# Recurrence before preparation in ScalarE's and VectorE's slots, and a later fetch of the samples' states, in a hybrid DeltaNet and mLSTM step

## The chip, the cores and the metric

The kernel runs on one core of one Trainium2 chip. The metric is the device time of one launch in microseconds. Before the change the median of three runs is 1997.52 us, from 1996.8 to 1998.51. All engines named here belong to that one core: TensorE (PE) multiplies, VectorE (DVE) and ScalarE (ACT) work elementwise, GpSimd (POOL) does the same more slowly, SyncE (SP) issues most of the transfers.

## The reference, cut to what matters

One decoder layer is computed for a prompt of 256 tokens and for 8 samples of 4 tokens, 288 tokens together. The part that the change touches is the gated DeltaNet mixer with its 8 heads of 128 by 128:

```python
c, new_gdn_conv = _causal_dwconv(g_qkv, gdn_conv_buf, gdn_conv_w)     # 4 taps
c = jax.nn.silu(c)
gq, gk, gv = jnp.split(c, [GDN_QK, 2 * GDN_QK], axis=-1)
gq = _l2norm(heads(gq, ...)) * (GDN_DK ** -0.5); gk = _l2norm(heads(gk, ...))
ut = jnp.eye(L) + a_strict                                            # unit triangular
u = triangular_solve(ut, v * beta[..., None]); w = triangular_solve(ut, k * (beta * jnp.exp(G))[..., None])
def step(S, xs):                                                      # over the chunks of a sequence
    v_new = uc - einsum('bhld,bhdv->bhlv', wc, S)
    o = einsum('bhld,bhdv->bhlv', qc * exp(Gc)[..., None], S) + einsum('bhij,bhjv->bhiv', qkc, v_new)
    S = S * exp(g_last)[..., None, None] + einsum('bhld,bhlv->bhdv', kc * exp(g_last[..., None] - Gc)[..., None], v_new)
    return S, o
go = _rmsnorm(go, gdn_norm_w) * jax.nn.silu(g_z)
```

Around it stand the input projection (2048 to 13 blocks of columns, the largest matrix product of the first half), an mLSTM mixer, a gated merge, an output projection and a convolutional feed-forward net.

## The kernel before

Every weight matrix product is done in three passes on TensorE: a weight block is split into a rounded upper part and a rest (ScalarE writes `w_hi`, VectorE subtracts and writes `w_lo`), and TensorE multiplies upper by upper, upper by rest and rest by upper. A block is four weight tiles of 128 by 128, so it takes 12 matmuls of 288 columns (lines 1718 to 1720).

The first stage of the program (`front`) is written out as 384 slots. In a slot TensorE first takes its small work for the mixers and then one block of the input projection. ScalarE and VectorE do the reverse: they first split the block for three slots later (ScalarE waits for TensorE to be done with the block of the slot before, because four blocks fit), VectorE copies out a finished column tile in every fourth slot, and then both take their small work for the mixers. That small work is written as lanes. A lane is a generator that yields the slot, counted from the lane's start, in which its next piece is due; in each slot the lanes are advanced in the order in which they stand in a list:

```python
def front(eng, each, lanes, lanes_first=False):
    for slot in range(SLOTS):
        ...
        each(slot)
        if not lanes_first:
            for lane in lanes:
                lane.upto(slot)
```

Each DeltaNet head has two lanes. `prepare(h)` does the convolution taps (`conv_out`), the sigmoid, the norms and the triangular inverse by doubling (`x_xt`, `p_sb`, levels 1 to 6), in slots 0 to 26 from its start. `scan(h)` is the recurrence over the two chunks of the prompt and over the samples, in slots 0 to 20 from its start. `PREP_AT` and `SCAN_AT` let `scan(h)` start in the same slot, 45 + 28h, as `prepare(h + 1)`. So for h from 0 to 6 a recurrence and the next head's preparation run together, 28 slots a head; `scan(7)` runs alone. Slots below are counted from this common start, slot 0. TensorE's list has the preparations before the recurrences; so have ScalarE's and VectorE's.

The pieces that matter, with their lines: on TensorE the product T0 (L1856, slot 0), the products that take its result `v_new` (L1861, L1862, slot 1), T1 from the residual `resid` (L1868, slot 5), the samples' product with their old state `S_sample` (L1873, slot 6), the sums of squares of q and k (L1781, slot 9) and the transposes of `x_xt` that open a level of the inverse (L1699; level 4 in slot 21). On ScalarE the first tap (L891, three instructions, slot 0), the fetch of `S_sample` (L955, slot 0, a DMA of ScalarE's queue), the copy of `v_new` (L957, slot 0), the last rows for the state output and their two DMAs (L896 to L900, slot 2). On VectorE the other taps (L1376, slots 0 to 2), the first state `S` (L1459, slot 1), `resid` (L1462, slot 3), the update of the samples' states (L1478, slot 19), the level's result `x_xt` (L1444; level 3 in slot 20) and the rest of the head's output `go_lo` (L1481, slot 20). On GpSimd the clamp ahead of the sigmoid (L677, from slot 3) and the squares (L685, from slot 7); GpSimd isn't tied to the slots.

Of the kernel before, what the change touches and what calls it, by code (L numbers as in the profile page):

```python
# [5 lines left out]
P = 128  # L6
F32 = mybir.dt.float32
F32R = mybir.dt.float32r
ACT = mybir.ActivationFunctionType
# [12 lines left out]
PREP_AT = [17 + 28 * h for h in range(8)]  # L22
SCAN_AT = [45 + 28 * h for h in range(8)]
MLSTM_AT = [274 + 14 * h for h in range(8)]
# [39 lines left out]
def build(nc, a, o):  # L64
# [10 lines left out]
    H = a["state_gdn_S"].shape[2]  # L75
# [46 lines left out]
    with ctx:  # L122
# [136 lines left out]
        vn = [sy.put(f"v_new{i}", [P, P]) for i in range(2)]  # L259
# [43 lines left out]
        bo, bw, bu = pm[:, 3], ps[:, 2], ps[:, 3]  # L303


        def sem(name):
            return ctx.enter_context(nc.semaphore(name))
# [30 lines left out]
        scan_a = Steps(sem("scan_act"), "vn0 vn1 ks_s vn_s sqo rs1 rs2 hi")  # L338
        scan_d = Steps(sem("scan_dve"), "S0 R1 S1 rs go ss1 ss2 lo")
        scan_p = Steps(sem("scan_pool"), "vnm sse goz")  # L340
        scan_t = Steps(sem("scan_pe"), "T0 u0 k1 T1 ksS u1 trS TS oS nrm Ss1 Ss2")
# [42 lines left out]
        def one(t, i):  # L384

            return t[:, bass.ds(i, 1)].rearrange("p a t -> p (a t)")
# [28 lines left out]
        def front(eng, each, lanes, lanes_first=False):  # L415
            for slot in range(SLOTS):
                if lanes_first:
# [7 lines that stand above are left out]
                lane.finish()  # L425
# [381 lines left out]
        def _(act):  # L807
# [143 lines left out]

            def scan(h):
                yield 0
                act.wait_ge(ss_out, 32 * h)
                act.dma_start(ss[:], a["state_gdn_S"][0][:, h].rearrange("b k v -> k b v")).then_inc(ss_in, 16)  # L955
                act.wait_ge(*scan_t.after("T0", h))
                nc.scalar.activation(vn[0][:], bw[:, 0:P], ACT.Copy).then_inc(*scan_a.done("vn0"))  # L957
                yield 5
                act.wait_ge(*scan_t.after("T1", h))
                nc.scalar.activation(vn[1][:], bw[:, 2 * P:3 * P], ACT.Copy).then_inc(*scan_a.done("vn1"))  # L960
                yield 6
                act.wait_ge(*scan_t.after("ksS", h))
                nc.scalar.activation(ks_s[:].rearrange("p r (b t) -> p r b t", t=L),
                                     bu[:, 2 * P:2 * P + 2 * TS].rearrange("p (b r t) -> p r b t", r=2, t=L), ACT.Copy).then_inc(*scan_a.done("ks_s"))
                yield 11
                act.wait_ge(*scan_t.after("TS", h))
                nc.scalar.activation(vn_s[:], bu[:, 2 * P + 2 * TS:3 * P + 2 * TS], ACT.Copy).then_inc(*scan_a.done("vn_s"))
                yield 14
                act.wait_ge(*scan_t.after("oS", h))
                act.wait_ge(*scan_d.before(h))  # L970
                nc.scalar.activation(sqo[:], bo[:, 0:T], ACT.Square).then_inc(*scan_a.done("sqo"))
                yield 15
                act.wait_ge(*scan_t.after("nrm", h))
                nc.scalar.activation(rso[:], bw[:, 0:T], ACT.Ln, bias=eps[:], scale=1.0 / P).then_inc(*scan_a.done("rs1"))
                yield 16
                act.wait_ge(*scan_a.after("rs1", h))
                nc.scalar.activation(rso[:], rso[:], ACT.Exp, scale=-0.5).then_inc(*scan_a.done("rs2"))
                yield 19
                act.wait_ge(*scan_p.after("goz", h))
                if h == 0:  # L980
                    for steps in (gate_d, gate_a, gate_t):
                        act.wait_ge(*steps.before(1))
                    act.wait_ge(grow_out, 16)
                    act.wait_ge(mrow_out, 16)
                nc.scalar.activation(one(go_hi, h), gout[:], ACT.Copy).then_inc(*scan_a.done("hi"))
                yield 20
                act.wait_ge(*scan_d.after("ss2", h))
                act.dma_start(o["p_S"][0, 0][h], S[:]).then_inc(ss_out, 16)
                act.dma_start(o["s_S"][0][:, h].rearrange("b k v -> k b v"), ss[:]).then_inc(ss_out, 16)

            def c_load(i):
                act.dma_start(cs[i % 2][:], a["state_ml_C"][0][:, i].rearrange("b v k -> v b k")).then_inc(cs_in, 16)

            def rows_load(i):
                act.dma_start(mrow[:], to_all(m_scr, i, MR)).then_inc(mrow_in, 16)

            def mlstm_first():
                yield 0
                for steps in (prep_d, prep_a, prep_p, prep_t, scan_d, scan_a, scan_p, scan_t):
                    act.wait_ge(*steps.before(H))  # L1000
                act.wait_ge(ss_out, 32 * H)
                act.wait_ge(lrow_out, 32 * H)
                act.wait_ge(mrow_out, 16)
                c_load(0)
                rows_load(0)
# [48 lines left out]
            def weights(slot):  # L1054
                split_hi(0, slot + 3, 4)

            front(act, weights, [Lane(0, gates_rows())] + [Lane(PREP_AT[h], prepare(h)) for h in range(H)]
                  + [Lane(SCAN_AT[h], scan(h)) for h in range(H)] + [Lane(MLSTM_AT[0] - 6, mlstm_first())]
                  + [Lane(MLSTM_AT[i], mlstm(i)) for i in range(H)])


# [127 lines left out]
        def _(dve):  # L1189
# [166 lines left out]
            def prepare(h):  # L1356
# [59 lines left out]
                for n, _, c in PARTS:  # L1416
                    d(f"bv{c}", ts(bv[0:n, c], pm[0:n, 1, c * P:(c + 1) * P], cols[0:n, 1, c, h:h + 1], None, ALU.mult))
# [32 lines left out]
            def scan(h):  # L1450
                x4, kq, qe, ke, pt, kg, bv, xx, ec = handed[h % 2]

                def d(name, instruction):
                    instruction.then_inc(*scan_d.done(name))

                yield 1
                dve.wait_ge(*scan_t.after("u0", h))
                dve.wait_ge(ss_out, 32 * h)
                d("S0", tc(S[:], bu[:, 0:P]))  # L1459
                yield 3  # L1460
                dve.wait_ge(*scan_t.after("k1", h))
                d("R1", stt(rr[:], bw[:, P:2 * P], nbeta[:, 1, h:h + 1], bv[:, 1], ALU.mult, ALU.add))  # L1462
                yield 8
                dve.wait_ge(*scan_t.after("u1", h))
                d("S1", stt(S[:], S[:], ec[:, 1:2], bu[:, P:2 * P], ALU.mult, ALU.add))
                yield 9
                dve.wait_ge(*scan_t.after("trS", h))
                d("rs", stt(r_s[:], bw[0:TS, 3 * P:], nbeta[0:TS, 2, h:h + 1], bv[0:TS, 2], ALU.mult, ALU.add))
                yield 17
                dve.wait_ge(*scan_a.after("rs2", h))  # L1470
                dve.wait_ge(*scan_a.before(h))
                d("go", stt(gout[:], bo[:, 0:T], wgn[:], rso[:], ALU.mult, ALU.mult))
                for k, bank, at in ((0, bu, 19), (1, bw, 19)):
                    yield at
                    dve.wait_ge(*scan_p.after("sse", h))
                    dve.wait_ge(*scan_t.after(f"Ss{k + 1}", h))
                    half = ss[:, 4 * k:4 * k + 4].rearrange("p b v -> p (b v)")
                    d(f"ss{k + 1}", tt(half, half, bank, ALU.add))  # L1478
                yield 20
                dve.wait_ge(*scan_a.after("hi", h))  # L1480
                d("lo", tt(one(go_lo, h), gout[:], one(go_hi, h).bitcast(F32), ALU.subtract))  # L1481

            def mlstm_first():
                yield 0
                for steps in (prep_a, prep_p, prep_t, scan_a, scan_p, scan_t):
                    dve.wait_ge(*steps.before(H))
                dve.wait_ge(ss_out, 32 * H)
                dve.wait_ge(lrow_out, 32 * H)
                nc.vector.memset(vt[:, :, P:], 1.0).then_inc(vt_ones, 1)

            def mlstm(i):
# [47 lines left out]
                for k, bank in enumerate((pm[:, 3], bw, pm[:, 2], pm[:, 1])):  # L1539
# [4 lines left out]
                d("lo", tt(one(mh_lo, i), mh[:], one(mh_hi, i).bitcast(F32), ALU.subtract))  # L1544

            front(dve, weights,
                  [Lane(0, gates_rows())] + [Lane(PREP_AT[h], prepare(h)) for h in range(H)]
                  + [Lane(SCAN_AT[h], scan(h)) for h in range(H)] + [Lane(MLSTM_AT[0] - 6, mlstm_first())]
                  + [Lane(MLSTM_AT[i], mlstm(i)) for i in range(H)])
            evacuate(SLOTS // 4 - 1)  # L1550

# [565 lines left out]
```

## Time and profile before

| what | value |
|---|---|
| median of three runs | 1997.52 us |
| profiled execution, its own time | 1997.32 us |
| its span | 1995.6 us |
| PE busy | 1945.9 us (98%) |
| DVE busy | 1218.3 us (61%) |
| ACT busy | 917.3 us (46%) |
| POOL busy | 193.3 us (10%) |
| mean granted TensorE clock | 0.991 |

The span is the time from the first to the last instruction of the profiled execution; 1.72 us lie around it, and this execution took 0.20 us less than the median. Busy times of matmuls overlap, since matmuls are pipelined: starts 0.13 us apart are shown with durations near 0.30 us. So a stall of TensorE is read from the distance of two starts in the timeline, and the idle time printed there is a little less. `[0.49 <-ACT v_new L957]` at a row's end says that the engine was idle for 0.49 us before this instruction and what ended it. ACTq is ScalarE's queue that issues transfers, as opposed to its arithmetic.

### The profile page before, as it was taken

To read this page: it belongs to the slowest core of one execution; us is meant where nothing else is said; L and a number is where in the kernel's file an instruction comes from. 1 tells how busy PE (TensorE), PEld (TensorE's weight loads), DVE (VectorE), ACT (ScalarE), POOL (GpSimd) and SP (SyncE) were. 2 spreads that over 40 slices of the span, in tenths; PEclk is the share of its full clock that TensorE was granted. 3 is DMA by queue.
4 is the path that set the end of the run, shared out by engine and by line. 5 is a ranking of instruction groups with operands and counts; after the bars stand their busy time and mean duration, and the time that the engine had idled before them with its cause. 6 is when DMAs were issued, how large, how long until landed. Compare 5 with 4: busy or idle time off the path is not lost.

```text
span 1995.6 us, 39057 instructions
## 1 busy us (share of the span) xinstructions
PE 1945.9 (98%) x14362; PEld 1889.1 (95%) x14362; DVE 1218.3 (61%) x2506; ACT 917.3 (46%) x1785; POOL 193.3 (10%) x318
## 2 busy tenths in 40 slices
PE   9899999999999999999999999999999999999997
PEld 8799999999999999999999999999999999999996
DVE  5656666666655556556655577664576764466743
ACT  5444444454444444445544444443445443344533
POOL 2111221112100101100012100000000000000032
PEclk9899999999999999999999999999999999999999
DMA  8445555554556566555676466656666655656551
GB/s 215 122 120 144 142 142 135 139 145 129 146 134 177 147 173 169 151 155 163 181 188 164 129 170 169 166 153 168 172 162 159 167 155 164 172 150 169 158 149 64
DMA packets 572456, 308.14 MB, mean 154 GB/s; under 512 B 10639, under 2 KB 566823, under 8 KB 572343
## 3 DMA queue, kind: packets, MB, share of 16 engines
q1 hardware_dynamic: 530515, 279.14, 51.9%
q10 hardware_dynamic: 41828, 27.49, 4.7%
q8 instruction: 71, 1.16, 0.3%
q14 instruction: 42, 0.34, 0.1%
HBM read 293.58 MB, written 13.02 MB: 154 GB/s over the span
## 4 chain that ended last, share of the span: by engine, by line
PE 87%; DVE 4%; ACT 3%; issue 3%; SPq 1%; ACTq 1%; POOL 1%; DMA 0%; DVEq 0%; POOLq 0%
PE products L1718 26%; PE products L1720 25%; PE products L1719 25%; PE mixer L1699 2%; DVE w_lo L556 1%; ACT w_hi L549 1%; PE mixer L1827 1%; PE mixer L1833 1%; PE mixer L1942 1%; PE products L1873 1%; PE mixer L1781 0%; PE products L1898 0%; PE products L1699 0%; ACT conv_out L891 0%; DVE u_val L1634 0%
## 5 line engine op out<-in xcount | busy, mean ns | idle before, releaser
L556 DVE TENSOR_TENSOR w_lo<-w_raw,w_hi 128x512 fp32r<-128x512 f32 x1037 | 721.6, 709 | 681.9 <-ACT w_hi L549 679.1
L549 ACT ACTIVATE w_hi<-w_raw 128x512 fp32r<-128x512 f32 x1037 | 632.1, 627 | 666.6 <-PE products L1720 644.1
L1718 PE MATMUL products<-h_hi,w_hi 128*128 128x288 f32 x1536 | 479.9, 312 | 1.6 <-DVE w_lo L556 1.5
L1719 PE MATMUL products<-h_lo,w_hi 128*128 128x288 f32 x1536 | 456.8, 297 | 0.0
L1720 PE MATMUL products<-h_hi,w_lo 128*128 128x288 f32 x1536 | 456.4, 297 | 0.0
L1718 PE MATMUL products<-f_hi,w_hi 128*128 128x288 f32 x1408 | 417.8, 297 | 1.0 <-ACT r L1109 1.0
L1720 PE MATMUL products<-f_hi,w_lo 128*128 128x288 f32 x1408 | 417.3, 296 | 0.0
L1719 PE MATMUL products<-f_lo,w_hi 128*128 128x288 f32 x1408 | 414.1, 294 | 0.0
L1718 PEld LDWEIGHTS products<-h_hi,w_hi 128*128 128x128 f32 x1536 | 292.2, 190 | 16.4 <-issue 10.1
L1719 PEld LDWEIGHTS products<-h_lo,w_hi 128*128 128x128 f32 x1536 | 291.5, 190 | 0.6
L1720 PEld LDWEIGHTS products<-h_hi,w_lo 128*128 128x128 f32 x1536 | 290.2, 189 | 0.0
L1719 PEld LDWEIGHTS products<-f_lo,w_hi 128*128 128x128 f32 x1408 | 267.2, 190 | 0.0
L1718 PEld LDWEIGHTS products<-f_hi,w_hi 128*128 128x128 f32 x1408 | 265.5, 189 | 1.5 <-issue 1.5
L1720 PEld LDWEIGHTS products<-f_hi,w_lo 128*128 128x128 f32 x1408 | 265.4, 189 | 0.0
L1718 PE MATMUL products<-u_hi,w_hi 128*128 128x288 f32 x704 | 209.8, 298 | 0.6 <-DVE u_lo L1663 0.6
L1719 PE MATMUL products<-u_lo,w_hi 128*128 128x288 f32 x704 | 209.4, 297 | 0.0
L1720 PE MATMUL products<-u_hi,w_lo 128*128 128x288 f32 x704 | 208.5, 296 | 0.0
L1718 PEld LDWEIGHTS products<-u_hi,w_hi 128*128 128x128 f32 x704 | 133.2, 189 | 0.8 <-DVE u_lo L1663 0.8
L1720 PEld LDWEIGHTS products<-u_hi,w_lo 128*128 128x128 f32 x704 | 133.1, 189 | 0.0
L1719 PEld LDWEIGHTS products<-u_lo,w_hi 128*128 128x128 f32 x704 | 133.0, 189 | 0.0
L1718 PE MATMUL products<-mix_hi,w_hi 128*128 128x288 f32 x256 | 76.5, 299 | 3.6 <-DVE mix_lo L1571 3.6
L1719 PE MATMUL products<-mix_lo,w_hi 128*128 128x288 f32 x256 | 76.2, 298 | 0.0
(426 smaller groups left out, 2296.4 us busy)
## 6 DMA issues: line engine op xcount, KB each, us to landing
w_raw<-in_w_in SPq DMA_DIRECT2D x95, 1024.0 KB, 6.0
w_raw<-in_w_up SPq DMA_DIRECT2D x88, 1024.0 KB, 5.8
w_raw<-in_w_down SPq DMA_DIRECT2D x32, 1024.0 KB, 5.8
w_raw<-in_w_out SPq DMA_DIRECT2D x16, 1024.0 KB, 7.4
w_raw<-in_w_down SPq DMA_DIRECT2D x16, 768.0 KB, 4.9
w_raw<-in_w_branch_a SPq DMA_DIRECT2D x8, 1024.0 KB, 5.2
w_raw<-in_w_branch_b SPq DMA_DIRECT2D x8, 1024.0 KB, 5.3
S_sample<-in_state_gdn_S ACTq DMA_DIRECT2D x8, 512.0 KB, 7.9
```

Of the source, the lines that this page charges most:

```text
L549: nc.scalar.activation(ring_slot(whi, whi2, n, ring), raw[:, s % slots, 4 * j:4 * j + 4], ACT.Copy).then_inc(hi_ready, 1)
L556: nc.vector.tensor_tensor(ring_slot(wlo, wlo2, n, ring), raw[:, s % slots, 4 * j:4 * j + 4], ring_slot(whi, whi2, n, ring).bitcast(F32), A ...
L1699: return nc.tensor.transpose(out, in_, ident[0:n, 0:n])
L1718: mm(out, w_hi, x_hi, start=start, stop=False)
L1719: mm(out, w_hi, x_lo, start=False, stop=False)
L1720: return mm(out, w_lo, x_hi, start=False, stop=stop)
L1827: last = mm(pm[0:n, 2, cc], nt[0:n, cc], xx[0:n, 0, cc], start=True, stop=True)
L1833: last = mm(pm[0:n, 0, cc], xx[0:n, 1, cc], psb[0:n, cc], start=True, stop=True)
L1873: last = mm(bu[:, 2 * P + 2 * b * L:2 * P + 2 * (b + 1) * L], ss[:, b], kq[:, :, cc], start=True, stop=True)
L1942: mm(pm[:, 0, TP + b * L:TP + (b + 1) * L], cts[:, b], qw[:, cc], start=False, stop=b == NB - 1)
```

## The change

In the lists of lanes of ScalarE and VectorE the recurrences now stand before the preparations; TensorE's and GpSimd's lists stay. In ScalarE's `scan` the copy of `v_new` comes first, and the wait for the samples' stored states and the fetch of the next ones come in slot 1 and no longer in slot 0. Nothing is added or taken away. All lines of `kernel.py` from 958 on are one higher in the changed kernel.

```diff
             def scan(h):
                 yield 0
+                act.wait_ge(*scan_t.after("T0", h))
+                nc.scalar.activation(vn[0][:], bw[:, 0:P], ACT.Copy).then_inc(*scan_a.done("vn0"))
+                yield 1
                 act.wait_ge(ss_out, 32 * h)
                 act.dma_start(ss[:], a["state_gdn_S"][0][:, h].rearrange("b k v -> k b v")).then_inc(ss_in, 16)
-                act.wait_ge(*scan_t.after("T0", h))
-                nc.scalar.activation(vn[0][:], bw[:, 0:P], ACT.Copy).then_inc(*scan_a.done("vn0"))
                 yield 5
...
-            front(act, weights, [Lane(0, gates_rows())] + [Lane(PREP_AT[h], prepare(h)) for h in range(H)]
-                  + [Lane(SCAN_AT[h], scan(h)) for h in range(H)] + [Lane(MLSTM_AT[0] - 6, mlstm_first())]
+            front(act, weights, [Lane(0, gates_rows())] + [Lane(SCAN_AT[h], scan(h)) for h in range(H)]
+                  + [Lane(PREP_AT[h], prepare(h)) for h in range(H)] + [Lane(MLSTM_AT[0] - 6, mlstm_first())]
...
-                  [Lane(0, gates_rows())] + [Lane(PREP_AT[h], prepare(h)) for h in range(H)]
-                  + [Lane(SCAN_AT[h], scan(h)) for h in range(H)] + [Lane(MLSTM_AT[0] - 6, mlstm_first())]
+                  [Lane(0, gates_rows())] + [Lane(SCAN_AT[h], scan(h)) for h in range(H)]
+                  + [Lane(PREP_AT[h], prepare(h)) for h in range(H)] + [Lane(MLSTM_AT[0] - 6, mlstm_first())]
```

On ScalarE, slots 0 to 3 of a head read as follows before (the last of the three `w_hi` is slot 0's, the two behind `v_new` are those of slots 1 and 2):

```order
L549 ACTIVATE w_hi<-w_raw 128x512 x3
L891 ACTIVATE conv_out<-gdn_qkv_127,gdn_conv_w_t 128x312 x3
L955 DMA S_sample<-in_state_gdn_S 128x8x128
L957 ACTIVATE v_new_160<-products 128x128
L549 ACTIVATE w_hi<-w_raw 128x512 x2
L896 ACTIVATE gdn_last_rows<-mixer 81x128
L898 DMA out_p_gconv<-gdn_last_rows 3x3x128
L900 DMA out_s_gconv<-gdn_last_rows 3x24x128
L549 ACTIVATE w_hi<-w_raw 128x512
```

and now:

```order
L549 ACTIVATE w_hi<-w_raw 128x512 x3
L955 ACTIVATE v_new_160<-products 128x128
L891 ACTIVATE conv_out<-gdn_qkv_127,gdn_conv_w_t 128x312 x3
L549 ACTIVATE w_hi<-w_raw 128x512
L958 DMA S_sample<-in_state_gdn_S 128x8x128
L549 ACTIVATE w_hi<-w_raw 128x512
L896 ACTIVATE gdn_last_rows<-mixer 81x128
L898 DMA out_p_gconv<-gdn_last_rows 3x3x128
```

The copy of `v_new` has moved ahead of the three taps, and the fetch behind slot 1's `w_hi`.

On VectorE, slots 0 to 3 of the same head read before:

```order
L556 TENSOR_TENSOR w_lo<-w_raw,w_hi 128x512
L1376 SCALAR_TENSOR_TENSOR conv_out<-gdn_qkv_127,gdn_conv_w_t,conv_out 128x312 x3
L556 TENSOR_TENSOR w_lo<-w_raw,w_hi 128x512
L1376 SCALAR_TENSOR_TENSOR conv_out<-gdn_qkv_127,gdn_conv_w_t,conv_out 128x312 x3
L1459 COPY S<-products 128x128
L556 TENSOR_TENSOR w_lo<-w_raw,w_hi 128x512
L1376 SCALAR_TENSOR_TENSOR conv_out<-gdn_qkv_127,gdn_conv_w_t,conv_out 128x312 x3
L1378 TENSOR_SCALAR sig<-z_157 128x288
L556 TENSOR_TENSOR w_lo<-w_raw,w_hi 128x512
L1345 TENSOR_TENSOR mqkvo<-products,r_token 128x288
L1462 SCALAR_TENSOR_TENSOR resid<-products,minus_beta,bv_149 128x128
```

and now, up to slot 2:

```order
L556 TENSOR_TENSOR w_lo<-w_raw,w_hi 128x512
L1377 SCALAR_TENSOR_TENSOR conv_out<-gdn_qkv_127,gdn_conv_w_t,conv_out 128x312 x3
L556 TENSOR_TENSOR w_lo<-w_raw,w_hi 128x512
L1460 COPY S<-products 128x128
L1377 SCALAR_TENSOR_TENSOR conv_out<-gdn_qkv_127,gdn_conv_w_t,conv_out 128x312 x3
L556 TENSOR_TENSOR w_lo<-w_raw,w_hi 128x512
```

Only the state's copy has changed places with slot 1's taps; what follows is as before.

On VectorE, slots 19 and 20 of the same head (`nt` is the next level's mask product, of the preparation) read before:

```order
L556 TENSOR_TENSOR w_lo<-w_raw,w_hi 128x512
L1322 TENSOR_TENSOR gdn_qkv_128<-products,r_token 128x256
L1323 TENSOR_TENSOR gdn_qkv_128<-products,r_token 128x8x4
L1439 TENSOR_TENSOR nt_136<-beta_decay,mask_level 128x256
L1478 TENSOR_TENSOR S_sample<-S_sample,products 128x512 x2
L556 TENSOR_TENSOR w_lo<-w_raw,w_hi 128x512
L1444 TENSOR_TENSOR x_xt_143<-x_xt_143,mixer 128x256
L1481 TENSOR_TENSOR go_lo<-gdn_out,go_hi 128x288
```

and now:

```order
L556 TENSOR_TENSOR w_lo<-w_raw,w_hi 128x512
L1323 TENSOR_TENSOR gdn_qkv_128<-products,r_token 128x256
L1324 TENSOR_TENSOR gdn_qkv_128<-products,r_token 128x8x4
L1479 TENSOR_TENSOR S_sample<-S_sample,products 128x512 x2
L1440 TENSOR_TENSOR nt_136<-beta_decay,mask_level 128x256
L556 TENSOR_TENSOR w_lo<-w_raw,w_hi 128x512
L1482 TENSOR_TENSOR go_lo<-gdn_out,go_hi 128x288
L1445 TENSOR_TENSOR x_xt_143<-x_xt_143,mixer 128x256
```

The samples' update has passed the mask product, and `go_lo` has passed the level's result `x_xt`. In other slots with work of both kinds the same exchange happens (ScalarE in slots 5, 14, 15 and 19, VectorE in slots 8 and 17).

## Rows read from the trace of the kernel before

**Rows 1.** The page, busy time of the engines.
```profile
PE 1945.9 (98%) x14362; PEld 1889.1 (95%) x14362; DVE 1218.3 (61%) x2506; ACT 917.3 (46%) x1785; POOL 193.3 (10%) x318
```

**Rows 2.** Waits of PE, whole span: total us, times, longest us.
```profile
PE mixer L1861 <- ACT v_new L957: 3.6, 7, 0.6
...
PE mixer L1699 <- DVE x_xt L1444: 1.4, 2, 1.0
...
PE products L1868 <- DVE resid L1462: 0.9, 5, 0.2
```

**Rows 3.** Windows, one head's 28 slots: us, busy (x) by engine, PEclk, DMA, GB/s.
```profile
453.50:518.10 64.60, 63.85 (x473) 59.86 (x472) 42.34 (x92) 30.73 (x65) 11.08 (x13) 1.00 0.52 139
```

**Rows 4.** Timeline of PE, head 5: start us, us, engine, line, instruction, idle and releaser.
```profile
453.49 0.38 PE L1856 MATMUL products<-bv,x_xt 128*128 128x128 f32 x2
...
455.31 0.27 PE L1699 MATMUL mixer<-ident,gdn_last_cols 128*81 128x128 f32 x1
...
456.07 0.49 PE L1861 MATMUL mixer<-pt,v_new 128*128 128x128 f32 x2 [0.49 <-ACT v_new L957]
...
463.14 0.29 PE L1720 MATMUL products<-h_hi,w_lo 128*128 128x288 f32 x1
...
463.58 0.49 PE L1868 MATMUL products<-resid,x_xt 128*128 128x128 f32 x2
...
472.75 1.22 PE L1781 MATMUL mixer<-sq,ones 128*128 128x288 f32 x4
...
502.81 0.29 PE L1720 MATMUL products<-h_hi,w_lo 128*128 128x288 f32 x1
503.21 0.44 PE L1699 MATMUL mixer<-ident,x_xt 128*128 128x128 f32 x2
```

**Rows 5.** Timeline of ACT and its queue, slots 0 to 3 of head 5.
```profile
454.02 0.40 ACTq L955 DMA_DIRECT2D S_sample<-in_state_gdn_S  x1
454.29 1.43 ACT L891 ACTIVATE conv_out<-gdn_qkv,gdn_conv_w_t 128x312 f32<-128x312 f32 x3
455.74 0.28 ACT L957 ACTIVATE v_new<-products 128x128 f32<-128x128 f32 x1
455.92 0.62 ACT L549 ACTIVATE w_hi<-w_raw 128x512 fp32r<-128x512 f32 x1
458.48 0.63 ACT L549 ACTIVATE w_hi<-w_raw 128x512 fp32r<-128x512 f32 x1 [1.95 <-PE products L1720]
```

**Rows 6.** Timeline of DVE, slots 0 to 3 of head 5.
```profile
455.02 1.44 DVE L1376 SCALAR_TENSOR_TENSOR conv_out<-gdn_qkv,gdn_conv_w_t,conv_out 128x312 f32<-128x312 f32 x3
456.57 0.69 DVE L556 TENSOR_TENSOR w_lo<-w_raw,w_hi 128x512 fp32r<-128x512 f32 x1
...
458.54 0.28 DVE L1459 COPY S<-products 128x128 f32<-128x128 f32 x1
459.15 0.69 DVE L556 TENSOR_TENSOR w_lo<-w_raw,w_hi 128x512 fp32r<-128x512 f32 x1 [0.32 <-ACT w_hi L549]
...
461.59 1.31 DVE L556 TENSOR_TENSOR w_lo<-w_raw,w_hi 128x512 fp32r<-128x512 f32 x1 [0.17 <-ACT w_hi L549]
...
463.19 0.34 DVE L1462 SCALAR_TENSOR_TENSOR resid<-products,minus_beta,bv 128x128 f32<-128x128 f32 x1
```

**Rows 7.** Timeline of POOL, slots 3 to 9 of head 5.
```profile
461.39 2.54 POOL L677 TENSOR_SCALAR sig<-conv_out 128x936 f32<-128x936 f32 x1 [24.71 <-DVE conv_out L1376]
...
471.15 1.53 POOL L685 TENSOR_TENSOR sq<-qkv 128x576 f32<-128x576 f32 x1 [1.67 <-DVE qkv L1384]
```

**Rows 8.** Timeline of DVE, slot 20 of head 5.
```profile
502.74 0.41 DVE L1444 TENSOR_TENSOR x_xt<-x_xt,mixer 128x256 f32<-128x256 f32 x1
503.07 0.45 DVE L1481 TENSOR_TENSOR go_lo<-gdn_out,go_hi 128x288 fp32r<-128x288 f32 x1
```

**Rows 9.** Line 955's landings, and PE's first use of that tile, head 5.
```profile
DMA to landing us min/median/max: 7.4/7.9/8.1
...
465.51 1.85 PE L1873 MATMUL products<-ke_qe,S_sample 128*128 128x8 f32 x16
```

## The prediction

> **What bounds the kernel now.** I read the page first: TensorE is busy for 98% of the span, every other engine for 61% or less [rows 1]. So only time in which TensorE stands still can be won, and about 50 us of the span are such time. Next I asked what TensorE waits for. Three of the waits lie where recurrence and preparation run together, and they come once a head: for ScalarE's `v_new`, for VectorE's `resid`, and for VectorE's `x_xt` [rows 2]. One head's 28 slots take 64.6 us, with the granted clock at 1.00, the higher of its two levels [rows 3]; so nothing in this stretch has to do with the clock.
>
> The view of waits prints modelled idle time. The true stall is the distance of starts, less the 0.13 us that separates two starts of back-to-back matmuls. In the timeline of head 5 [rows 4]:
> - slot 1, `v_new`: L1699 starts at 455.31, L1861 at 456.07. That is 0.76 us, so 0.63 of stall. Of the 0.63, 0.49 are printed as idle.
> - slot 5, `resid`: 463.14 to 463.58, 0.44, so 0.31 of stall.
> - slot 21, `x_xt` of level 3: 502.81 to 503.21, 0.40, so 0.27 of stall.
> - slot 9, the sums of squares at 472.75: no idle time is marked. But the squares end on GpSimd at 471.15 + 1.53 = 472.68 [rows 7], 0.07 us before their use. This step has no slack.
>
> Seven heads have this pattern (the view of waits counts the `v_new` wait seven times [rows 2]), so the three stalls together are some 7 x 1.21 = 8.5 us, 0.4% of the time. That is all that can be won here, and how much of it depends on who is late next.
>
> **The change, first part: slots 0 to 9.** Today ScalarE does three taps (454.29, 1.43 us) and then `v_new` (455.74 to 456.02) [rows 5]. T0, on which `v_new` waits, ends at 453.49 + 0.38 = 453.87 [rows 4], before the taps start, so in the new order `v_new` can start where the taps do now and ends near 454.29 + 0.28 = 454.57, before L1699 of slot 1 has even started (455.31). The stall of 0.63 us goes whole. The price on ScalarE is that the taps come later by `v_new`'s step, 455.92 - 455.74 = 0.18 us [rows 5]. VectorE's first taps start at 455.02 [rows 6], when the first of ScalarE's three (0.48 us each) would just be done in the new order too, at 454.29 + 0.18 + 0.48 = 454.95; I cost that at nothing to 0.1.
>
> TensorE is then 0.63 us early. What is late next is the preparation. Its chain runs: VectorE's nine taps in slots 0 to 2, GpSimd's clamp, three sigmoid passes on ScalarE, VectorE's q, k, v, GpSimd's squares, TensorE's sums in slot 9. The chain can come forward only by the time that VectorE is idle inside it, since VectorE's work there stays the same: `S` is copied before the taps of slot 1 instead of behind them, and both stood ahead of slot 2's taps already. That idle time is 0.32 us before slot 2's `w_lo` (released by `w_hi`, which itself waited for TensorE's block [rows 5]) and 456.57 - (455.02 + 1.44) = 0.11 before slot 1's [rows 6]. So the chain gains 0.43. It ends at a step without slack, and TensorE, 0.63 early, has to wait 0.20 there: the gain of the first part is 0.43 us a head. The exchange of `v_new`'s second copy with the third sigmoid pass in slot 5 adds one small copy to the chain, but slot 6's `w_hi` and `w_lo` stand behind both in either order, and q, k, v behind those, so it adds nothing. `resid` in slot 3 stays behind the slot's `w_lo` and evacuation; it comes forward by 0.43 as well, plus at most the 0.17 idle before that `w_lo` [rows 6], so its stall stays near 0.31 and is not won.
>
> Bounds: nothing, if the chain doesn't move, and 0.63, if the sums have more slack than GpSimd's row shows.
>
> **Second part: slots 19 to 21.** VectorE now takes `go_lo` before `x_xt`. Today `x_xt` ends at 502.74 + 0.41 = 503.15 and `go_lo` at 503.07 + 0.45 = 503.52 [rows 8]; exchanged, the second of them ends at 503.52 still, so `x_xt` is 503.52 - 503.15 = 0.37 us later. TensorE already stalls on just this `x_xt` [rows 2, 4], so nothing covers it: the stall of 0.27 becomes 0.64, a loss of 0.37 us a head. In slot 19 the samples' update passes the mask product, both before slot 20's `w_lo`; their sum is the same, and the mask product is used in slot 21 only. Behind `x_xt` on TensorE stand the level's product and the whole block of slot 21, so the loss isn't given back. Bounds: nothing, if VectorE gains idle time ahead of it, to 0.45, the whole of `go_lo`.
>
> **Third part, costed at nothing.** ScalarE's exchanges in slots 14, 15 and 19 delay results that TensorE takes in the next slot or at that slot's end, each by one or two ScalarE instructions; no wait for them shows now [rows 2], and `v_new`'s 0.28 and the taps' 0.48 are the size of such an instruction [rows 5]. If one lost its cover it would cost up to 0.3 us a head. The fetch of the samples' states: its issue moves from 454.02 to slot 1, behind a `w_hi` that starts near 455.9 [rows 5], so by about 1.9 us to 456.0. It landed 7.4 to 8.1 us after its issue, so at 464.1 at the latest; TensorE uses it at 465.51 [rows 9], or 464.9 with 0.63 gained. The cover shrinks from 3.4 us to 0.8 and holds. What stands behind the fetch on ScalarE's queue is slot 2's `w_hi`, which waits for TensorE anyway (1.95 us idle [rows 5]).
>
> **The sum.** 0.43 - 0.37 = 0.06 us a head, times 7: 0.4 us less. The profiled execution would go from 1997.32 to 1996.9; it lies 0.20 under the median of the runs, so for the median 1997.1 us. That is within 0.2% (4.0 us, about what a measurement of this kernel can tell from no change).
>
> **Rivals.**
> *A, the wait only moves, and the loss stays: 2000.1 us.* If the preparation doesn't come forward, TensorE waits its whole 0.63 us in slot 9 and still loses 0.37 in slot 21: 7 x 0.37 = 2.6 us slower. This is decided in slot 3. Today GpSimd's clamp starts at 461.39 [rows 7] and slot 3's `w_lo` 0.20 us later, at 461.59, and takes 1.31 us where the others take 0.69 [rows 6]. In the new order the clamp would come 0.43 earlier, to 460.96, and `w_lo`, whose idle 0.17 goes as well, to 460.99: 0.03 us apart. If `w_lo` is first and holds the clamp up by the 0.43, A holds; if by as much as `w_lo` is held up now, 1.31 - 0.69 = 0.62 us, the chain is 0.19 later than today and the time is 2001.4. For it: two starts so near to each other. Against it: today's order of the two, which the sum keeps. The Trainium skill, "SBUF — State Buffer", section "SBUF: two separate sides", says that VectorE with two SBUF inputs and GpSimd share a port pair, that the one which starts first keeps it for its whole instruction, and that the other fully blocks; by that rule the clamp would wait out the whole `w_lo`. The rows bear out that `w_lo` is held up beside the clamp, but not to the clamp's end: it ended at 462.90, 1.03 us before the clamp.
> *B, the loss is covered: 1994.5 us.* If VectorE reaches slot 20 with idle time to spare, `go_lo` costs nothing and 7 x 0.43 = 3.0 us remain (with the whole 0.63, 4.4 us and 1993.1). Against it: TensorE already stalls on this `x_xt` [rows 4].
> *C, the fetch comes late: about 2005 us.* It decides from a landing 8.9 us after issue on (464.9 - 456.0), 0.8 above the longest of eight [rows 9]. At 1 us more than that, 8 heads lose 8 us. Against it: it starts later beside the same weight transfer, which by then has less left.
> *D, the order doesn't matter: 1997.5 us.* That would need `v_new` to be held by something other than the taps. Against it: it starts 0.02 us after their end (454.29 + 1.43 = 455.72, then 455.74 [rows 5]).
>
> **Chances.** The forecast 0.55, A 0.22, B 0.13, C 0.04, D 0.03, anything else 0.03. The forecast's own range is 1995.6 to 1998.6 (each of its two terms by 0.1 us a head, and the spread of the runs). With A and most of B the range is 1993.8 to 2000.8. Faster by over 0.2% (below 1993.5) needs B at its bound: 0.05. Slower by over 0.2% (above 2001.5) needs C, or A with the clamp held long: 0.07. Within 0.2%: 0.88.
>
> **What would show it.** In the waits of TensorE L1861's wait for `v_new` should be gone, L1868's for `resid` about as large as now, L1781 should wait some 0.2 us for GpSimd's squares in each of the seven heads, and L1699's wait for `x_xt` should grow by 0.37. A head should take 64.5 us. If L1781 waits 0.6 us, A holds, and the clamp will then start behind `w_lo`; if L1699's wait doesn't grow, B; if L1873 waits for the fetch, C. The forecast is wrong if a head's 28 slots change by more than 0.4 us either way.

## The result: 0.23% slower, 2002.24 us

The changed kernel takes 2002.24 us in the median of 15 runs (1997.72 to 2004.86), the kernel before 1997.52 us in 15 runs of the same chip (1993.87 to 2000.18). The ratio is 1.0023, with an interval of 1.0015 to 1.0031: 3.0 to 6.2 us slower. Forecast were 1997.1 us, within 1993.8 to 2000.8.

In this part the lines from 958 on have numbers one higher than in the kernel before, since the change adds a line: L1862 is the former L1861, L1782 the former L1781. The copy of `v_new` is L955 now, the fetch L958.

**Where TensorE waits.** The page gives TensorE 4.5 us less of busy time over a span 1.3 us longer, and GpSimd 4.1 us more with the same 318 instructions [rows 1]:

```profile
PE 1941.4 (97%) x14362; PEld 1885.1 (94%) x14362; DVE 1212.8 (61%) x2506; ACT 915.4 (46%) x1785; POOL 197.4 (10%) x318
```

The view of TensorE's waits (total us, times, longest us), against [rows 2]:

```profile
PE mixer L1782 <- POOL sq L685: 10.8, 8, 3.9
...
PE mixer L1700 <- DVE x_xt L1445: 4.4, 9, 1.0
```

The waits for `v_new` and for `resid` are gone, both. Instead TensorE waits for GpSimd's squares. One of the eight waits, of 3.9 us, belongs to the preparation at the start, which runs with no recurrence beside it, and the kernel before has it too; the seven others come to 6.9 us, 0.98 each. The wait for `x_xt` has grown by 3.0 us, over seven heads.

**One head.** From T0 of slot 0 to T0 of the next head, mean of the seven distances in each trace, a head takes 64.58 us before and 65.24 us after. That is 0.66 us a head and 4.6 us in all, what the medians differ by (4.7). The window over head 5, against [rows 3] (granted clock 1.00 in both, the higher level):

```profile
456.61:521.88 65.27, 63.78 (x473) 59.85 (x472) 41.61 (x93) 30.45 (x65) 11.64 (x13) 1.00 0.52 138
```

**Where in the head.** Head 5 begins at 456.61, 3.12 us later than in the trace before, so times are compared from T0 on (453.49 before [rows 4]). TensorE:

```profile
456.61 0.39 PE L1857 MATMUL products<-bv,x_xt 128*128 128x128 f32 x2
...
458.43 0.27 PE L1700 MATMUL mixer<-ident,gdn_last_cols 128*81 128x128 f32 x1
458.54 0.39 PE L1862 MATMUL mixer<-pt,v_new 128*128 128x128 f32 x2
...
465.63 0.39 PE L1869 MATMUL products<-resid,x_xt 128*128 128x128 f32 x2
...
467.46 1.85 PE L1874 MATMUL products<-ke_qe,S_sample 128*128 128x8 f32 x16
...
472.31 0.29 PE L1721 MATMUL products<-h_hi,w_lo 128*128 128x288 f32 x1
472.62 0.49 PE L1878 MATMUL mixer<-ke_qe,S 128*128 128x128 f32 x2
...
474.86 0.29 PE L1721 MATMUL products<-h_hi,w_lo 128*128 128x288 f32 x1
476.14 0.51 PE L1782 MATMUL mixer<-sq,ones 128*128 128x288 f32 x1 [0.98 <-POOL sq L685]
...
506.98 0.44 PE L1700 MATMUL mixer<-ident,x_xt 128*128 128x128 f32 x2 [0.48 <-DVE x_xt L1445]
```

- `v_new`, slot 1: L1862 starts 1.93 us after T0, before 2.58. It is 0.65 earlier and follows L1700 by 0.11.
- The samples' products, slot 6: L1874 starts 10.85 after T0, before 12.02 [rows 9]. TensorE is now 1.17 us early, because the stall for `resid` went as well.
- Slot 9: L1782 starts 19.53 after T0, L1781 started at 19.26 [rows 4]. The 1.17 are lost and 0.27 more; 1.15 of the stall stand just ahead of L1782 (474.86 to 476.14, less 0.13), the other 0.29 in slot 8 at L1878 (472.31 to 472.62, less 0.13, and the 0.11 that this product itself takes longer), which needs ScalarE's copy `ks_sample`.
- Slot 21: L1700 starts 50.37 after T0, before 49.72 [rows 4]. That is 0.65 later: the 0.27, and 0.38 for `x_xt`.

**Why slot 9 is late.** The chain of the preparation, engine by engine. ScalarE, against [rows 5]:

```profile
456.87 0.63 ACT L549 ACTIVATE w_hi<-w_raw 128x512 fp32r<-128x512 f32 x1 [0.97 <-PE products L1721]
457.53 0.28 ACT L955 ACTIVATE v_new<-products 128x128 f32<-128x128 f32 x1
457.70 1.44 ACT L891 ACTIVATE conv_out<-gdn_qkv,gdn_conv_w_t 128x312 f32<-128x312 f32 x3
...
458.72 0.40 ACTq L958 DMA_DIRECT2D S_sample<-in_state_gdn_S  x1
...
467.28 1.22 ACT L905 ACTIVATE sig<-sig 128x1224 f32<-128x1224 f32 x1 [3.36 <-POOL sig L677]
...
470.57 0.26 ACT L961 ACTIVATE v_new<-products 128x128 f32<-128x128 f32 x1
470.73 1.21 ACT L911 ACTIVATE sig<-sig 128x1224 f32<-128x1224 f32 x1
```

VectorE, against [rows 6, 8]:

```profile
458.38 1.45 DVE L1377 SCALAR_TENSOR_TENSOR conv_out<-gdn_qkv,gdn_conv_w_t,conv_out 128x312 f32<-128x312 f32 x3 [0.15 <-ACT conv_out L891]
459.75 0.68 DVE L556 TENSOR_TENSOR w_lo<-w_raw,w_hi 128x512 fp32r<-128x512 f32 x1
...
461.92 0.68 DVE L556 TENSOR_TENSOR w_lo<-w_raw,w_hi 128x512 fp32r<-128x512 f32 x1
...
464.10 0.68 DVE L556 TENSOR_TENSOR w_lo<-w_raw,w_hi 128x512 fp32r<-128x512 f32 x1
...
472.49 0.95 DVE L556 TENSOR_TENSOR w_lo<-w_raw,w_hi 128x512 fp32r<-128x512 f32 x1 [1.10 <-ACT w_hi L549]
473.36 0.94 DVE L1384 TENSOR_TENSOR qkv<-conv_out,sig 128x768 f32<-128x768 f32 x1
...
506.14 0.45 DVE L1482 TENSOR_TENSOR go_lo<-gdn_out,go_hi 128x288 fp32r<-128x288 f32 x1
506.51 0.41 DVE L1445 TENSOR_TENSOR x_xt<-x_xt,mixer 128x256 f32<-128x256 f32 x1
```

GpSimd, against [rows 7]:

```profile
464.15 3.04 POOL L677 TENSOR_SCALAR sig<-conv_out 128x936 f32<-128x936 f32 x1 [24.85 <-DVE conv_out L1377]
472.09 0.80 POOL L681 TENSOR_TENSOR z<-z,sig 128x288 f32<-128x288 f32 x1 [4.90 <-ACT sig L911]
474.56 1.53 POOL L685 TENSOR_TENSOR sq<-qkv 128x576 f32<-128x576 f32 x1 [1.67 <-DVE qkv L1385]
```

The clamp starts 7.54 us after T0, 7.90 before: the chain did come forward, by 0.36. But slot 3's `w_lo` starts first now, 0.05 us ahead (464.10 and 464.15; before it was second, by 0.20 [rows 6, 7]). With that the two have changed places in their durations too: `w_lo` 0.68 us (1.31 before), the clamp 3.04 (2.54 before). The clamp ends 10.58 after T0, 10.44 before. In slot 5 the third sigmoid pass (L911) stands behind `v_new`'s second copy. It starts 14.12 after T0, before 13.82: the 0.14 by which the clamp ends later, and 0.16 more. The rows of the kernel before, of ScalarE, GpSimd and VectorE:

```profile
467.31 1.21 ACT L911 ACTIVATE sig<-sig 128x1224 f32<-128x1224 f32 x1
```

```profile
468.67 0.81 POOL L681 TENSOR_TENSOR z<-z,sig 128x288 f32<-128x288 f32 x1 [4.74 <-ACT sig L911]
```

```profile
469.23 0.80 DVE L556 TENSOR_TENSOR w_lo<-w_raw,w_hi 128x512 fp32r<-128x512 f32 x1 [1.10 <-ACT w_hi L549]
```

The pass reaches q, k and v by way of GpSimd. GpSimd's product L681 starts when the pass is done, and slot 6's `w_lo`, which stands ahead of q, k and v on VectorE, is lengthened beside it: `w_lo` starts 15.88 after T0 (15.74 before) and takes 0.95 us (0.80 before), so that it ends 1.35 us after L681's start (1.36 before). q, k and v follow at once (473.36). The squares end at 476.09, 19.48 after T0; before 19.19 [rows 7].

That the clamp is longer in every head is seen in its line (min, median, max in ns; the eighth clamp is that of the first head, which has no recurrence beside it). The changed kernel:

```profile
L677 POOL TENSOR_SCALAR sig<-conv_out x8: 3031/3040/3045, 70.5 to 529.4; 128x936 f32<-128x936 f32 x8
```

and the kernel before, where 3057 is the first head's:

```profile
L677 POOL TENSOR_SCALAR sig<-conv_out x8: 2545/2546/3057, 69.5 to 526.0; 128x936 f32<-128x936 f32 x8
```

**Why the two profiled executions are only 1.35 us apart** (1998.67 and 1997.32). The changed kernel's is 4.4 us behind when the heads are done, near 600 us, and stays so; it gets 1.4 us back near 997 us and 1.6 near 1636. The windows there (us, busy by engine, PEclk, DMA, GB/s), the changed kernel:

```profile
995.00:1010.00 15.00, 11.44 (x81) 10.38 (x80) 8.98 (x16) 7.74 (x16) 0.00 (x0) 1.00 0.42 119
1634.00:1642.00 8.00, 5.68 (x43) 5.46 (x42) 6.09 (x15) 3.16 (x7) 1.18 (x4) 1.00 0.28 77
```

and the kernel before:

```profile
995.00:1010.00 15.00, 13.22 (x83) 12.08 (x84) 7.29 (x13) 8.17 (x16) 0.82 (x2) 0.89 0.41 115
1634.00:1642.00 8.00, 6.67 (x38) 6.67 (x39) 4.88 (x10) 3.35 (x6) 1.18 (x4) 0.79 0.22 66
```

Both are boundaries of stages that the change doesn't touch. The clock stayed at its higher level in one execution and was lower for part of the window in the other. Such places make the time of one execution scatter by some us, more than the effects below, so the experiments are read from the mean distance of T0 to T0 in the trace, and the timed runs stand beside it.

### The profile page after: what moved, and what is told of

Its sections match the earlier page's. It is cut to its first block, busy times and chain, and to the rows that moved or that the text cites. A ratio compares the mean times of both kernels' runs of the same rounds, so it can differ in the third digit from the quotient of the medians.

```text
span 1996.9 us, 39057 instructions
## 1 busy us (share of the span) xinstructions
PE 1941.4 (97%) x14362; PEld 1885.1 (94%) x14362; DVE 1212.8 (61%) x2506; ACT 915.4 (46%) x1785; POOL 197.4 (10%) x318
## 4 chain that ended last, share of the span: by engine, by line
PE 77%; DVE 8%; issue 5%; ACT 4%; POOL 3%; SPq 1%; ACTq 1%; DVEq 0%; DMA 0%; POOLq 0%
PE products L1719 23%; PE products L1721 22%; PE products L1720 22%; DVE w_lo L556 2%; PE mixer L1700 2%; ACT w_hi L549 2%; DVE conv_out L1377 2%; POOL sig L677 1%; PE mixer L1828 1%; PE mixer L1834 1%; PE mixer L1943 1%; POOL sq L685 1%; DVE u_gate L1635 1%; DVE u_val L1635 1%; PE mixer L1782 1%
```

## The experiments

Theory 1 puts the 0.66 us a head down to three places: (a) the clamp behind slot 3's `w_lo`, 0.50; (b) the third sigmoid pass behind `v_new`'s second copy, 0.16; (c) `go_lo` ahead of `x_xt`, 0.37; against a gain of 0.36 by which the chain comes forward. Its rivals put the loss on the fetch or on one engine's order alone. The kernels that were timed in several runs, against the kernel before on the same chip (1997.52 us for the changed kernel, 1996.93 for the four behind it, 1997.01 for the last three):

| kernel | us a head | against before | median, us | ratio, interval |
|---|---|---|---|---|
| changed kernel | 65.24 | +0.66 | 2002.24 | 1.0023, 1.0015 to 1.0031 |
| ScalarE's order alone | 64.87 | +0.29 | 1998.93 | 1.0006, 0.9997 to 1.0015 |
| VectorE's order alone | 64.96 | +0.38 | 1998.48 | 1.0011, 1.0002 to 1.0020 |
| changed, `go_lo` last | 64.86 | +0.28 | 1997.47 | 1.0008, 0.9998 to 1.0017 |
| changed, clamp first | 64.75 | +0.17 | 1999.45 | 1.0011, 1.0002 to 1.0020 |
| before, `w_lo` first | 65.10 | +0.52 | 1999.15 | 1.0017, 1.0007 to 1.0027 |
| changed, all three undone | 64.22 | -0.36 | 1995.75 | 0.9989, 0.9981 to 0.9998 |
| further | 63.93 | -0.65 | 1991.05 | 0.9970, 0.9961 to 0.9980 |

For "ScalarE's order alone" and "`go_lo` last" the interval of the timed runs contains 1: the times alone don't tell these kernels from the one before, and what is said of them rests on the traces. There the seven distances of a kernel lie within 0.14 us of each other in every kernel.

**ScalarE's order alone** (the changed kernel with VectorE's list as it was):

```diff
-                  [Lane(0, gates_rows())] + [Lane(SCAN_AT[h], scan(h)) for h in range(H)]
-                  + [Lane(PREP_AT[h], prepare(h)) for h in range(H)] + [Lane(MLSTM_AT[0] - 6, mlstm_first())]
+                  [Lane(0, gates_rows())] + [Lane(PREP_AT[h], prepare(h)) for h in range(H)]
+                  + [Lane(SCAN_AT[h], scan(h)) for h in range(H)] + [Lane(MLSTM_AT[0] - 6, mlstm_first())]
```

> ScalarE's part alone: its list and its scan as changed, VectorE's list as before. Theory 1 (three causes: slot 3's w_lo starts just ahead of GpSimd's clamp and holds it up by 0.5 us; in slot 5 the copy of v_new stands ahead of the third sigmoid pass, 0.16; in slot 20 go_lo stands ahead of x_xt, 0.37): the first two stay, since VectorE's work up to slot 3 has the same sum in either order; clamp 3.04 us, TensorE's level-4 transposes wait about 0.25 us, a head's 28 slots 64.85 to 64.9 us (64.58 before, 65.24 with the whole change), time about 2 us over before. Theory 2 (the loss is VectorE's order alone): 64.0 to 64.2 us a head, 3 us under before.

A head takes 64.87 us. TensorE's waits:

```profile
PE mixer L1782 <- POOL sq L685: 10.8, 8, 3.9
...
PE mixer L1700 <- DVE x_xt L1445: 1.4, 2, 1.0
```

The whole wait for the squares is there without VectorE's new order, and the one for `x_xt` is as before. So (a) and (b) come from ScalarE's part.

**VectorE's order alone** (the same edit the other way round, in the kernel before):

> VectorE's list alone as changed, ScalarE as before. Theory 1: v_new still comes behind the taps, so TensorE keeps its 0.63 us stall in slot 1 and nothing runs early; the clamp starts ahead of slot 3's w_lo as before (2.55 us); only go_lo ahead of x_xt costs, 0.37 us a head: 64.95 us a head, time 2.6 us over before. Theory 2 (the whole loss is VectorE's order): 65.2 us a head, 4.6 us over.

A head takes 64.96 us. TensorE's waits:

```profile
PE mixer L1699 <- DVE x_xt L1444: 4.4, 9, 1.0
...
PE mixer L1861 <- ACT v_new L957: 3.6, 7, 0.6
...
PE products L1868 <- DVE resid L1462: 1.2, 7, 0.2
```

Here the wait for `x_xt` has grown, by 3.0 us. The one for `resid` is counted in two more heads, but L1868 starts where it did (10.11 us after T0, the mean of seven heads, in both). The two halves, +0.29 and +0.38, add to 0.67: they don't act on each other.

**`go_lo` last** (the changed kernel; `go_lo` leaves the recurrence for a lane of its own at the list's end, still in slot 20):

```diff
+            def rest(h):
                 yield 20
                 dve.wait_ge(*scan_a.after("hi", h))
-                d("lo", tt(one(go_lo, h), gout[:], one(go_hi, h).bitcast(F32), ALU.subtract))
+                tt(one(go_lo, h), gout[:], one(go_hi, h).bitcast(F32), ALU.subtract).then_inc(*scan_d.done("lo"))
...
-                  + [Lane(PREP_AT[h], prepare(h)) for h in range(H)] + [Lane(MLSTM_AT[0] - 6, mlstm_first())]
+                  + [Lane(PREP_AT[h], prepare(h)) for h in range(H)] + [Lane(SCAN_AT[h], rest(h)) for h in range(H)]
+                  + [Lane(MLSTM_AT[0] - 6, mlstm_first())]
```

> The whole change, but go_lo stays behind x_xt in slot 20 (a lane of its own at the end of VectorE's list). Theory 1: the level-4 wait falls by 0.37 us, all else stays: 64.87 us a head, about 2.6 us under the changed kernel and 2 over before. Rival (VectorE is late there for another reason, the samples' update ahead of the mask product in slot 19): 65.2 us, no difference from the changed kernel.

0.38 of the 0.66 us go, and the wait for `x_xt` is back at 1.4 us, two times (both at the start, ahead of the first recurrence). (c) is this one instruction; the samples' updates in slot 19, which this kernel leaves ahead, cost nothing.

**Clamp first** (the changed kernel; in slot 3 the slot's evacuation goes ahead of `w_lo`, which so starts behind the clamp):

```diff
             def weights(slot):
+                early = slot - 3 in SCAN_AT
+                if early:
+                    evacuate(slot // 4 - 1)
                 split_lo(0, slot + 3, 4)
...
-                if slot >= 12 and slot % 4 == 0:
+                if slot >= 12 and slot % 4 == 0 and not early:
```

> The whole change, but in slot 3 VectorE copies the finished column tile out before it writes w_lo, so that GpSimd's clamp starts first. Theory 1: clamp 2.55 us again, w_lo 1.3 us, the squares 0.5 us earlier in the head, TensorE's wait for them 0.5 us instead of 1.0, 64.74 us a head, 3.5 us under the changed kernel. Rival (the preparation is late because the taps are behind v_new on ScalarE): clamp's length changes nothing, 65.2 us.

0.49 of the 0.66 go. VectorE:

```profile
461.85 0.45 DVE L1346 TENSOR_TENSOR mqkvo<-products,r_token 128x288 f32<-128x288 f32 x1
462.22 1.20 DVE L556 TENSOR_TENSOR w_lo<-w_raw,w_hi 128x512 fp32r<-128x512 f32 x1
```

and GpSimd:

```profile
461.90 2.55 POOL L677 TENSOR_SCALAR sig<-conv_out 128x936 f32<-128x936 f32 x1 [24.83 <-DVE conv_out L1380]
```

The clamp has its 2.55 us back and `w_lo` is the long one. That the evacuation starts 0.05 us ahead of the clamp doesn't lengthen it, although `w_lo` with the same lead did.

**`w_lo` first in the kernel before.** The counter-test: the rows of ScalarE's preparation that stood in slot 2 go to slot 3, nothing else. In the kernel before this reverses the two starts.

```diff
-                yield 2
+                yield 3
                 act.wait_ge(*prep_t.after("last", h))
```

> Nothing of the change; from before, only the last rows and their two DMAs on ScalarE move from slot 2 to slot 3, behind slot 3's w_hi, so that VectorE's w_lo of slot 3 can start some 0.05 us ahead of GpSimd's clamp. Theory 1 (who starts first decides): w_lo takes 0.69 us and the clamp 3.05 us, the squares come 0.5 us later, TensorE waits about 0.5 us for them, the wait for resid goes; 65.08 us a head, time 3.5 us over before. Rival (the clamp is longer for another reason, the new order's traffic in the earlier slots): clamp 2.55 us and 64.3 to 64.6 us a head.

A head takes 65.10 us, 0.52 more. VectorE's timeline in head 5:

```profile
462.20 0.69 DVE L556 TENSOR_TENSOR w_lo<-w_raw,w_hi 128x512 fp32r<-128x512 f32 x1
```

and GpSimd's:

```profile
462.25 3.04 POOL L677 TENSOR_SCALAR sig<-conv_out 128x936 f32<-128x936 f32 x1 [24.74 <-DVE conv_out L1376]
```

The loss (a) can so be made without the change and taken away with it. All of it lies in which of two instructions starts first.

**Third sigmoid first** (the changed kernel; `v_new`'s second copy goes from slot 5 to slot 6; one execution, 2000.74 us):

```diff
-                yield 5
+                yield 6
                 act.wait_ge(*scan_t.after("T1", h))
                 nc.scalar.activation(vn[1][:], bw[:, 2 * P:3 * P], ACT.Copy).then_inc(*scan_a.done("vn1"))
-                yield 6
```

> The whole change, but v_new's second copy on ScalarE moves from slot 5 to slot 6, behind slot 6's w_hi, so that the third sigmoid pass comes first in slot 5 as before. Theory 1: the pass, q, k, v and the squares come 0.16 us earlier in the head, a head's 28 slots take 65.08 us (65.24 with the change). Rival (the exchange adds nothing, as the prediction had it, since slot 6's w_hi and w_lo stand behind both): 65.24.

A head takes 65.08 us, 0.16 less than in the changed kernel. That is (b).

**Fetch in slot 0** (the changed kernel; the wait and the fetch go back to slot 0, behind `v_new`'s copy; one execution, 2004.34 us, inside the changed kernel's 1997.72 to 2004.86):

```diff
-                yield 1
                 act.wait_ge(ss_out, 32 * h)
```

> The whole change, but the fetch of the samples' states stands in slot 0 again, behind v_new's copy. All theories with the three causes: the fetch is hidden wherever it is issued, 65.24 us a head as with the change, landing 7.4 to 8.1 us after issue as before. Rival (a late fetch costs something, rival C of the prediction): under 65.2 us a head.

A head takes 65.23 us: nothing changes, so the later fetch has no part in the loss. Its landings (us from issue) in this kernel:

```profile
DMA to landing us min/median/max: 7.7/8.1/8.6
```

and in the changed one, where the fetch is issued a slot later:

```profile
DMA to landing us min/median/max: 5.6/6.1/6.8
```

**All three undone** (the edits of "`go_lo` last", "clamp first" and "third sigmoid first" together):

> The whole change with all three causes undone together: the column tile copied out ahead of w_lo in slot 3, the third sigmoid pass first in slot 5, go_lo behind x_xt in slot 20. Theory 1: the three add up, 0.50 + 0.16 + 0.37 = 1.03 us a head under the change: 64.21 us, clamp 2.55 us, time 2.6 us under before. Rival (they cover each other): 64.5 or more.

A head takes 64.22 us, 1.02 less than in the changed kernel, where the three alone took 0.38 + 0.49 + 0.16 = 1.03. What remains against the kernel before is -0.36, the chain's gain. TensorE's waits:

```profile
PE mixer L1787 <- POOL sq L685: 5.3, 8, 3.9
...
PE mixer L1705 <- DVE x_xt L1447: 1.4, 2, 1.0
...
PE products L1874 <- DVE resid L1465: 1.3, 7, 0.2
```

The squares cost (5.3 - 3.9) / 7 = 0.2 us a head and `resid` 0.19: this is the picture that was forecast for the first part of the change.

**Further.** On top of it: `v_new`'s copy goes between ScalarE's first and second tap, so that VectorE's taps needn't wait for it; `resid` goes ahead of `w_lo` in slot 3; the samples' updates go behind `x_xt` in slot 20, and their stores to slot 22. The core of it:

```diff
+                    if t == 0 and h > 0:
+                        first_copy(h - 1)
...
                     evacuate(slot // 4 - 1)
+                    residual(SCAN_AT.index(slot - 3))
                 split_lo(0, slot + 3, 4)
```

> A version meant to beat both: as the one with the three undone, and v_new's copy between ScalarE's first and second tap, resid ahead of w_lo in slot 3, the samples' update behind x_xt and go_lo in slot 20, the stores of the states in slot 22. Theory 1 (the preparation's chain to the squares and the x_xt of level 3 are what is left): TensorE's waits for v_new, resid and x_xt gone, about 0.1 us left for the squares; 63.8 us a head, time 5.5 us under before. Rival (another step of no slack comes next): 64.1 to 64.3 us.

1991.05 us in the median of 9 runs (1987.76 to 1994.07): 0.3% under the kernel before, and the fastest here. A head takes 63.93 us, 0.13 more than expected. TensorE's waits:

```profile
PE mixer L1795 <- POOL sq L685: 8.1, 8, 3.9
...
PE mixer L1713 <- DVE x_xt L1459: 1.4, 2, 1.0
```

The waits for `v_new`, `resid` and, in the heads, `x_xt` are gone, but (8.1 - 3.9) / 7 = 0.6 us a head are left for the squares where 0.1 was expected: the preparation's chain is what ends last here. The traces show where the 0.6 comes from (means of seven heads, from T0): without the stall for `resid` TensorE is at the samples' products 0.45 earlier than with "all three undone" (10.83 and 11.28), but the squares end only 0.05 earlier (18.78 and 18.83). So `resid`'s stall has moved to the squares, and what is won over "all three undone" (0.29) is these 0.05 and about the 0.2 of the stall for `x_xt`.

## Why the prediction was wrong

**The step that failed** is "So the chain gains 0.43". By the trace the clamp came forward by 0.36 and the squares went back by 0.28; a head changed by 0.66, which is over the 0.4 that was named as the sign of being wrong. Three terms were mis-sized:

- 0.07, which is what is left of two misreadings that nearly cancel. VectorE's first taps were costed "at nothing to 0.1"; they start 1.77 us after T0 where they started 1.53 after it [rows 4, 6], 0.24 later. `v_new`'s copy doesn't start where ScalarE's taps did: it starts 0.92 after T0 where they started 0.80 after it [rows 4, 5], although slot 0's `w_hi` starts 0.26 after T0 in both kernels (why is not shown), and the taps follow the copy by 0.17. On the other side the idle time inside VectorE's chain was larger than the 0.43 read from ends. By the starts, slot 1's `w_lo` comes 1.37 after the first taps (1.55 before) and slot 2's 2.17 after that (2.58 before [rows 6]): 0.59 us are gone. 0.59 - 0.24 = 0.35, and 0.36 came. That this is near 0.43 is luck. Slot 0's `w_hi` before:

```profile
453.75 0.63 ACT L549 ACTIVATE w_hi<-w_raw 128x512 fp32r<-128x512 f32 x1 [0.98 <-PE products L1720]
```

- 0.50: the clamp. The place was named, as rival A, with the right test: two starts 0.03 us apart by the rows. The order then fell the other way, by 0.05 us. What the prediction held against it, "today's order of the two, which the sum keeps", was no argument: a difference of 0.03 between starts that were each worked out to about 0.1 says nothing on the order. The experiments with the clamp first and with `w_lo` first show this cause from both sides.
- 0.16: the exchange in slot 5 "adds nothing". The reason was that slot 6's `w_hi` and `w_lo` stand behind both instructions. This held for the start of that `w_lo`: it is 0.14 later, as much as the clamp's end. But GpSimd's L681 hangs on the third sigmoid pass itself, and L681 lengthens that `w_lo` by 0.15. "Third sigmoid first" shows the price, 0.16 of `v_new`'s 0.26; the way through L681 is read from the traces and was not tried by itself.

Together -0.36 + 0.50 + 0.16 = +0.30, against 0.27 measured at L1782.

**Rival A** was the mechanism ("If L1781 waits 0.6 us, A holds, and the clamp will then start behind `w_lo`": it waits 0.98 and the clamp does). Its upper price, 2001.4, was 0.19 + 0.37 = 0.56 us a head, where 0.66 were measured: slot 5's 0.16 and the taps' 0.07 were missing, and the clamp was priced by what `w_lo` loses, 0.62, where it lost 0.50. The Trainium skill, "SBUF — State Buffer", section "SBUF: two separate sides", says that the engine which starts first keeps the shared port pair for its whole instruction and that the other fully blocks. What agrees is that the start decides: in each of the trace rows above the one that starts first has its short time (`w_lo` 0.68, the clamp 2.55). That the second waits out the whole first instruction nearly agrees for the clamp, which lost 0.50 to a `w_lo` that ran for 0.63 more. It doesn't agree for `w_lo` behind the clamp: `w_lo` lost 0.5 to 0.6 and ended 1.0 us before the clamp.

**The second part was right**: 0.37 forecast for `go_lo`, 0.38 measured, by one instruction. Its wait was misread, though. The two waits for `x_xt` in [rows 2] are not those of the heads; by the trace they lie near 110 and 124 us, ahead of the first recurrence. In the seven heads the two starts of slot 21 are 0.30 to 0.40 apart before, 0.35 in the mean, so the stall was 0.22 and not head 5's 0.27.

**The third part** was right on the fetch and on slots 14, 15 and 19, where no wait appeared.

**`resid`** was expected to stay at 0.31; it went. It stands behind slot 3's `w_lo`, and what shortened `w_lo` by 0.63 is what lengthened the clamp. This gave nothing: TensorE was only earlier at the step where the squares are late. With the clamp first the wait is back (1.3 us, seven heads, in "all three undone").

**The stalls themselves were read too small.** L1862 follows L1700 by 0.11 now, where it was 0.76 [rows 4], and the product itself takes 0.39 instead of 0.49; the way from T0 to L1874 is 1.17 shorter, where 0.63 + 0.31 = 0.94 had been read as stall. In these rows the product behind a stall takes 0.10 us longer (0.49 and not 0.38 to 0.39, at `v_new` and `resid` before and at L1878 now), and the distance of starts ahead of it doesn't hold that. It didn't change the result, since all that was early was waited off in slot 9.

## What to carry to other kernels

A wait that is removed ahead of a step without slack comes back at that step, and then the time is set by the chain that ends there: follow that chain instruction by instruction and price each one that is put ahead of its links, small copies too, with what its delay shifts on an engine that slows another. Where an early move brings the starts of two engines that slow each other to within 0.1 us, the order is open: work out both outcomes and, in the code, make the one that the long chain needs go first. Inside a slot, what others wait for goes before what is needed only later (`x_xt` before `go_lo`), whichever lane it comes from; and effects of 0.1% are read from the period of the repeating stretch, not from one total.

## What the runs showed that was not expected

- A lead of 0.05 us between VectorE's `w_lo` and GpSimd's clamp decides which of them is lengthened by 0.5 us, in each of the seven heads where the two meet (a clamp of 3.04 us in the changed kernel, of 2.55 with the clamp first).
- A `w_lo` that starts behind the clamp ends 1.51 us after the clamp's start, however far behind it starts: 0.20 us in the kernel before, 0.33 with the clamp first and 0.58 in "further" (means of seven heads; it takes 1.31, 1.19 and 0.93 us). So it is held for about the first 0.8 us of the clamp's 2.55 (an estimate: 1.51 less its own 0.68), not to the clamp's end. Why was not tried.
- The fetch, issued 2.11 us after T0 and not 0.53 [rows 5], took less time to land: 5.6 to 6.8 us, where it took 7.4 to 8.1 [rows 9]. So it arrived at about the same time as before. Why was not tried.
- The granted clock at the same boundary of two stages differs from execution to execution: 1.00 and 0.89 above, and 0.66 over the same 15 us in three of the other kernels. It moved a single total by 1.4 to 1.6 us in each of the two windows shown.
